# Weighted one-hot rows made token by token with a two-scalar operation

**Profile.** One profiled execution on the slowest core, in us unless ns is written; L12 is line 12 of the kernel. 1 busy time (PEld: TensorE's weight loads), 2 busy tenths in 40 slices (PEclk: granted clock), 3 DMA queues, 4 the chain that ended last, 5 costly groups with the idle time before them and its releaser, 6 DMA issues.

```text
span 2043.0 us, 23964 instructions
## 1 busy us (share of the span) xinstructions
PE 1942.4 (95%) x9007; PEld 1255.0 (61%) x9007; DVE 1190.6 (58%) x2972; ACT 445.9 (22%) x1045; POOL 870.7 (43%) x785
## 2 busy tenths in 40 slices
PE   8999999999889999999998888999999989999998
PEld 7688886956775887885676765444445543333332
DVE  1022101003896888788899989887867775444321
ACT  2233211111202454121211354000013321101112
POOL 0000000000684423445658355844557776666543
PEclk9999999999999999999999568999999999999999
DMA  7543454434999877999899677999999999999997
GB/s 237 147 121 109 148 155 144 145 103 136 373 388 349 280 255 239 369 386 388 331 359 371 221 261 243 410 409 409 409 376 348 344 334 410 409 409 409 409 389 278
DMA packets 252439, 613.48 MB, mean 300 GB/s; under 512 B 18676, under 2 KB 121124, under 8 KB 252324
## 3 DMA queue, kind: packets, MB, share of 16 engines
q0 software_dynamic: 110592, 402.70, 52.5%
q1 hardware_dynamic: 141120, 208.17, 29.7%
q10 hardware_dynamic: 612, 1.07, 0.2%
HBM read 609.77 MB, written 2.10 MB: 300 GB/s over the span
## 4 chain that ended last, share of the span: by engine, by line
PE 65%; DMA 13%; DVE 9%; POOL 7%; issue 3%; another core or an unknown queue 1%; ACT 1%; SPq 0%; POOLq 0%; DVEq 0%; ACTq 0%
PE ps L617 26%; PE ps L896 11%; PE ps L846 8%; DMA u_rows<-in_peer_u_dram,idx 7%; PE ps L632 7%; POOL u_rows L576 5%; DVE u_rows L1391 4%; PE ps L886 3%; PE ps L659 3%; POOL v_rows L590 2%; DMA wring<-in_w_in_dram 2%; DMA v_rows<-in_peer_v_dram,idx_turned 2%; PE ps L646 1%; PE ps L685 1%
## 5 line engine op out<-in xcount | busy, mean ns | idle before, releaser
L576 POOL DMA_INDIRECT u_rows<-in_peer_u_dram,idx x512 | 584.5, 1142 | 977.1 <-DVE idx L1378 508.2
L1391 DVE CUSTOM_DVE_ANT_0 u_rows<-u_rows,xn 128x1024 f32<-128x1024 f32 x512 | 621.3, 1217 | 177.8 <-DMA u_rows<-in_peer_u_dram,idx 165.2
L617 PE MATMUL ps<-xT,wring 128*128 128x256 f32 x2432 | 553.1, 386 | 22.3 <-DMA wring<-in_w_in_dram 10.1
L617 PEld LDWEIGHTS ps<-xT,wring 128*128 128x128 f32 x2432 | 464.0, 193 | 90.8 <-DMA wring<-in_w_in_dram 11.0
L896 PE MATMUL ps<-d_rows,gates 128*128 128x512 f32 x1024 | 456.3, 600 | 0.8 <-issue 0.8
L896 PEld LDWEIGHTS ps<-d_rows,gates 128*128 128x128 f32 x1024 | 190.7, 191 | 266.6 <-issue 266.6
L846 PE MATMUL ps<-v_rows,diag 64*64 64x512 f32 x1928 | 256.9, 633 | 18.9 <-DMA v_rows<-in_peer_v_dram,idx_turned 16.4
L590 POOL DMA_INDIRECT v_rows<-in_peer_v_dram,idx x121 | 135.4, 1119 | 131.3 <-PE ps L846 98.6
L886 PEld LDWEIGHTS ps<-hot_b,hot_a 128*128 128x128 f32 x1024 | 147.2, 230 | 55.4 <-issue 36.0
L886 PE MATMUL ps<-hot_b,hot_a 128*128 128x64 f32 x1024 | 155.0, 318 | 19.3 <-DVE hot_b L1458 11.0
L1091 ACT ACTIVATE diag<-ident,wgt 128x64 f32<-128x64 f32 x256 | 75.8, 336 | 435.6 <-PE ps L846 351.5
(11 more groups left out here) (201 smaller groups left out, 1747.0 us busy)
## 6 DMA issues: line engine op xcount, KB each, us to landing
wring<-in_w_in_dram SPq DMA_DIRECT2D x128, 512.0 KB
d_rows<-in_peer_v_dram SPq DMA_DIRECT2D x128, 512.0 KB
wring<-in_peer_w_query_dram SPq DMA_DIRECT2D x32, 512.0 KB
wring<-in_w_branch_conv_dram SPq DMA_DIRECT2D x16, 512.0 KB
wring<-in_w_branch_attn_dram SPq DMA_DIRECT2D x16, 512.0 KB
wring<-in_w_out_dram SPq DMA_DIRECT2D x16, 512.0 KB
wring<-in_xattn_wq_dram SPq DMA_DIRECT2D x16, 512.0 KB
wring<-in_xattn_wo_dram SPq DMA_DIRECT2D x16, 512.0 KB
```

The source lines that it names most:

```text
L576: pool.indirect_dma_start(out=u_rows[:, n % URING, :], out_offset=None, in_=peer_u[0], in_offset=bass.IndirectOffsetOnAxis(ap=experts_of(g ...
L617: mm = pe.matmul(bank(job)[:, 0:HN], w[:, k % 4, P * b:P * (b + 1)], act[:, k, :], start=(k == 0), stop=(k == KT - 1))
L1391: dve.tensor_tensor_reduce(out=u, in0=u, in1=(xn2 if h else xn1)[:, i, :], scale=1.0, scalar=0.0, op0=ALU.mult, op1=ALU.add, accum_out=dot ...
```

**Timings so far.**

| | before |
|---|---|
| time, median of three | 2029.2 us |
| profiled execution, span | 2043.0 us |
| TensorE (PE) busy | 1942.4 us (95%) |
| VectorE (DVE) busy | 1190.6 us (58%) |
| GpSimd (POOL) busy | 870.7 us (43%) |
| ScalarE (ACT) busy | 445.9 us (22%) |
| comparison of `hot_b`, L1453 | 64 of 684 ns, 43.7 us |
| product of `hot_b`, L1458 | 64 of 692 ns, 44.3 us |
| first and last start of L1453 | 1131.6 and 1662.3 us |

**Computes.**

```python
def peer_ffn(xn, w_query, sub_keys, expert_u, expert_v):
    q = (xn @ w_query).reshape(b, s, PEER_HEADS, 2, PEER_HALF)
    sc = jnp.einsum('bshcd,hcnd->bshcn', q, sub_keys)      # 8 heads, 2 halves, 128 keys
    top_s, top_i = lax.top_k(sc, 16)
    ...                                                    # 16 of 256 pairs: expert = 128 * e1 + e2
    gates = jax.nn.softmax(best_s, axis=-1)
    def chunk_fn(args):
        xb, ib, gb = args
        u = expert_u[ib]
        act = jax.nn.gelu(jnp.einsum('ced,cd->ce', u, xb))
        return jnp.einsum('ce,ced->cd', gb * act, expert_v[ib])
```

**Patch.** VectorE makes the weighted one-hot rows of e2 in one pass instead of two. For each of the eight tokens, one operation compares the 64 numbers of `iota_b` with the token's e2 and multiplies the outcome by the token's weight; both are scalars that differ by partition, read from `e2T` and `wT`. The semaphore between the two old passes goes. `hot_a`, the placement of the chunks and all other engines' instructions stay.

```diff
@@ -1450,14 +1449,11 @@
-                dve.tensor_tensor(hot_b[:, ch % 2, :, :],
-                                  e2T[:, i, o:o + 8].unsqueeze(2).to_broadcast([P, 8, 64]),
-                                  iota_b[:, 64 * hf:64 * (hf + 1)].unsqueeze(1).to_broadcast([P, 8, 64]),
-                                  ALU.is_equal).then_inc(hot_half, 1)
-                dve.wait_ge(hot_half, ch + 1)
-                dve.tensor_tensor(hot_b[:, ch % 2, :, :], hot_b[:, ch % 2, :, :],
-                                  wT[:, i, o:o + 8].unsqueeze(2).to_broadcast([P, 8, 64]),
-                                  ALU.mult).then_inc(hot_rdy, 1)
+                for t in range(8):
+                    last = dve.tensor_scalar(hot_b[:, ch % 2, t, :], iota_b[:, 64 * hf:64 * (hf + 1)],
+                                             e2T[:, i, o + t:o + t + 1], wT[:, i, o + t:o + t + 1],
+                                             ALU.is_equal, ALU.mult)
+                last.then_inc(hot_rdy, 1)
```

More of the change, by code:

```diff
@@ L398, in build_trunk @@
         t_out = sem("t_out")
-        hot_half = sem("hot_half")
         hot_rdy = sem("hot_rdy")
```

**After the run.** The edit cost 0.82% of the run time.

The changed kernel took 2044.05 us, median of six runs (2040.39 to 2051.28), against 2028.95 us for the kernel before (2023.14 to 2031.21). The ratio is 1.0082, 95% interval 1.0062 to 1.0103: slower by 16.6 us (0.0082 x 2028.95), between 12.6 and 20.9 us.

The account below looks back on a forecast made before the run. VectorE was taken to bind in the first gate-build burst, with idle room in the second. 2029.2 us plus about 6.5 us for thirty-two first-burst chunks gave 2036 us, range 2021 to 2056 us.

Parts of the forecast that it names:

- Slower, by VectorE's time: Gate-build bursts: eight small operations hold VectorE some 0.2 us a chunk longer than the pair; slower by over 0.3%, chance 0.49.
- The step: Each small two-scalar operation on 64 columns, back to back on VectorE: 0.19 us, so eight cost about 1.5 us a chunk.
- The first burst: About 1130 to 1262 us, VectorE busy 46.18 of 50 us and binding: thirty-two chunks add about 6.5 us.
- The second burst: VectorE busy 36.65 of 50 us, DMA share 0.95: its share of the added time goes into idle time, adding nothing.
- the forecast's own rule: VectorE's added time per chunk is charged in full for thirty-two chunks of the first burst, and nothing for the second.
- The way to "faster": Small operations at 0.14 us a step save 0.2 us a chunk, about 2022 us; faster by over 0.3%, chance 0.18.
- The 0.25 to 0.3 us a step at the other end: Small operations at this step cost 0.7 to 1.1 us more a chunk, and the time goes to 2050 us or above.

Follow-up runs that it names:

- e2T: Not a run: a buffer in the code, from which VectorE reads each token's e2 as a scalar that differs by partition.
- e1T: Not a run: a buffer in the code, an input with `iota_a` of the VectorE operation that writes `hot_a`.

**Why the prediction was right in its direction and too small in its size.**

**Slower, by VectorE's time.** The forecast said that eight small operations hold VectorE longer than the two wide ones and that this makes the kernel slower. It does: 2044.05 us against 2028.95 us, ratio 1.0082. The gate matrix is built in 64 chunks of eight tokens, 32 in a first burst (steps 268 to 300 of the expert stage) and 32 in a second (steps 407 to 432). The main cause is that the weighted one-hot rows of a chunk hold VectorE 1.80 us instead of 1.34 us. Two kernels with the pair of wide operations and one useless operation of about 0.5 us a chunk, in the first or the second burst alone, each lost 10.1 us (ratios 1.0050, with 1.0030 to 1.0070 and 1.0035 to 1.0065). With the same 512 small operations made cheaper, by leaving out the second scalar and its product, a chunk took 1.30 us and the kernel 0.9992 (0.9968 to 1.0015) of the time before.

**The step was mis-sized.** The forecast took 0.19 us for each small operation, 1.5 us a chunk, 0.2 us more than the pair; it measured 0.223 us, 1.80 us, 0.46 us more. The estimate came from operations with one scalar per partition. Such a step is 0.16 us on 64 columns; the second scalar with its product adds 0.06 us, which the forecast did not price.

**The first burst gives back part.** The forecast took the first burst as held by VectorE and charged VectorE's added time there in full. By the measured 0.46 us that would be 14.7 us. With the new form in chunks 0 to 31 only, the kernel lost 9.3 us (4.9 to 13.6 by its interval), and the stretch that holds the burst took 144.9 us against 132.8 to 135.4 us in four traces with the pair of wide operations there. VectorE was busy 141.28 us of 144.9 us in place of 125.8 us of 135.4 us in the kernel before: of some 15 us added, up to 6 us went into gaps. About half of that were waits for TensorE to free a buffer of one-hot rows: those of `hot_a` fell from 4.8 us in the kernel before to 1.8 us here.

**The second burst was not idle room.** This step failed. The forecast read VectorE's 36.65 busy us of 50 as time into which its share would vanish. With the new form in chunks 32 to 63 only, the kernel lost 7.7 us (4.0 to 11.1), almost half of the whole. By the measured price of a chunk the forecast's own rule would have given 14.7 us, close to the 16.6 us measured, but by luck: it charges the first burst too much and the second nothing.

The traces show what stands behind the second burst. GpSimd issues some 101 row gathers there, one after another, and 0.30 us passes after each. From dot product 413 on it has no other idle time of note, but in the trace of the kernel before. So GpSimd sets the pace there, before and after, and VectorE, which waits 19 us in the changed kernel, does not. Two windows from dot product 413 to 433, first of the changed kernel, then with the new form in the first burst only, so with the pair here (stretch, length, then busy us of PE, PEld, DVE, ACT and POOL, clock, DMA share, GB/s):

```profile
1537.50:1662.50 125.00, 108.34 (x900) 63.52 (x892) 106.39 (x323) 41.34 (x91) 99.71 (x84) 0.99 0.96 351
```

```profile
1538.50:1654.60 116.10, 106.08 (x883) 61.66 (x876) 94.36 (x179) 40.08 (x88) 91.72 (x81) 0.99 0.98 363
```

This part takes 124.3 to 125.0 us in the three traces with the longer chunk in the second burst, 114.0 to 118.3 us in four with the shorter one, and 120.2 us in the disturbed trace of the kernel before. In the two windows shown gathers take 99.7 and 91.7 us, and the pauses of 0.30 us between them nearly all the rest. With six small operations in place of the eight the part takes 114.0 us, 89.3 us of it gathers, with as many gathers to within one or two (81 to 83).

What makes a gather long can be read from the two timelines. First the changed kernel, GpSimd and under it VectorE at the same time:

```profile
1561.81 1.42 POOL L589 DMA_INDIRECT v_rows<-in_peer_v_dram,idx  x1 [0.30 <-issue]
1563.53 0.94 POOL L589 DMA_INDIRECT v_rows<-in_peer_v_dram,idx_turned  x1 [0.30 <-issue]
1564.78 1.37 POOL L575 DMA_INDIRECT u_rows<-in_peer_u_dram,idx  x1 [0.30 <-issue]
1566.45 1.59 POOL L589 DMA_INDIRECT v_rows<-in_peer_v_dram,idx  x1 [0.30 <-issue]
...
1561.19 1.23 DVE L1449 TENSOR_TENSOR hot_a<-e1T,iota_a 128x1024 f32<-128x1024 f32 x1 [3.76 <-PE ps L885]
1562.34 1.87 DVE L1453 TENSOR_SCALAR hot_b<-iota_b,e2T,wT 128x64 f32<-128x64 f32 x8
1564.13 1.21 DVE L1390 CUSTOM_DVE_ANT_0 u_rows<-u_rows,xn 128x1024 f32<-128x1024 f32 x1
...
1566.02 1.21 DVE L1449 TENSOR_TENSOR hot_a<-e1T,iota_a 128x1024 f32<-128x1024 f32 x1
```

Then the same with the pair:

```profile
1564.87 1.49 POOL L590 DMA_INDIRECT v_rows<-in_peer_v_dram,idx  x1 [0.30 <-issue]
1566.66 1.02 POOL L590 DMA_INDIRECT v_rows<-in_peer_v_dram,idx_turned  x1 [0.30 <-issue]
1567.99 0.93 POOL L590 DMA_INDIRECT v_rows<-in_peer_v_dram,idx  x1 [0.30 <-issue]
...
1564.34 1.21 DVE L1450 TENSOR_TENSOR hot_a<-e1T,iota_a 128x1024 f32<-128x1024 f32 x1
1565.47 0.68 DVE L1460 TENSOR_TENSOR hot_b<-e2T,iota_b 128x512 f32<-128x512 f32 x1
1566.18 0.69 DVE L1465 TENSOR_TENSOR hot_b<-hot_b,wT 128x512 f32<-128x512 f32 x1
1566.79 1.22 DVE L1391 CUSTOM_DVE_ANT_0 u_rows<-u_rows,xn 128x1024 f32<-128x1024 f32 x1
```

A gather that starts while a dot product or a comparison for `hot_a` is under way ends 0.81 us after that operation: the one from 1564.78 ends at 1566.15, and the dot product had ended at 1565.34. In the second stretches of the eight traces 307 of 310 gathers that started over 0.15 us before such an operation's end ended 0.79 to 0.83 us behind it. Beside the pair the gather from 1566.66 ends at 1567.68, 0.81 us after the pair's product. A gather that starts beside an idle VectorE lasts 0.93 to 0.94 us (all of 128), and so does one that starts in a small operation of the new form (121 of 123), though VectorE is busy then. So it is not how busy VectorE is that lengthens a gather, but which operation it finds under way. The added 0.46 us makes the dot product run later, so that the third gather of a chunk starts in the middle of it and not at its end. In the three traces with the longer chunk 24 or 25 gathers start in a dot product and last 1.38 us in the mean; in the five with the shorter one 23 or 24 do, mostly near its end, and last 0.94 to 1.10 us.

The Trainium skill, page "SBUF — State Buffer", section "SBUF: two separate sides", says that VectorE and GpSimd share one pair of ports as an exclusive lock, and that a VectorE operation with two inputs in SBUF, if it starts first, keeps a GpSimd operation that reads SBUF out until it has ended. The dot product and the comparison for `hot_a` have two such inputs, a gather reads its row numbers from `idx` by its name in the view, and the 0.81 us from the end of the one to the end of the other agree with that. What was shown by experiment is that VectorE's time in the second burst costs, and that the form of the operation does not; that it costs through longer gathers is read from the traces, and no run changed the gathers alone.

**The rivals.** The way to "faster" named in the forecast, 0.14 us a step with scalars read for nothing, fell with the measured 0.223 us a step; even with one scalar a step took 0.16 us. The 0.25 to 0.3 us a step at the other end was not reached either.

**What to carry to other kernels.**

Price a run of small operations by the distance between their starts, and in the form that will run: here 64 columns cost 0.16 us with a comparison and one scalar, and 0.223 us with a comparison, a product and two, so eight of them (1.80 us) lose to two passes over 512 columns (1.34 us). The idle time of an engine is not free room when it works beside another that sets the pace: look at whether the pacing engine's own operations last longer beside certain operations of the first, and where in its cycle they start. To learn whether time or form is the cause, add the same time in another form, and take the time out of the new form.

**What the runs showed of the hardware.**

- On VectorE a second scalar read per partition, together with the product that uses it, cost 0.06 us an operation (0.223 against 0.16 us a step, medians of 307 and 247 ns for one operation), on 64 columns of float32.
- One step of 64 columns with one scalar costs 0.16 us, so more than half of it is not the columns: comparisons last 684 ns over 512 columns and 1214 ns over 1024, 1.0 ns for each further column, which makes 0.07 us for 64. The Trainium skill, page "VectorE: DVE Perf Modes", section "The TRN2 errata — SBUF-src ops pay a fixed extra latency per instruction", says that each VectorE instruction on SBUF data pays a fixed extra latency, so that many small tiles pay it each time; these rows agree.
- A row gather issued by GpSimd lasts 0.94 us beside an idle VectorE or when it starts in a small one-input operation, and ends 0.81 us after a dot product or `hot_a` comparison that it finds under way, so up to about 2 us; 0.30 us passes after it. VectorE's added 0.46 us a chunk, in either form, took the sum of some 101 gathers from a range of 111 to 115 us up to 121 to 122 us.
